# A bidirectional mLSTM and pooling block: the forward pass in a new order, y transposed by DMA, the pooled map folded into a weight, and the convolution in 64x64 matmuls

**Profile.** How to read it: one execution, slowest core, us unless ns; L and a number is a source line. 1 busy time by engine, 2 the same in 40 slices (tenths; PEclk the granted TensorE clock), 3 DMA queues, 4 the chain that set the end, 5 groups by cost and what they waited for, 6 DMA issues and landing times.

```text
span 1826.5 us, 33771 instructions; the slowest of 8 cores (1815.7 to 1826.5 us)
## 1 busy us (share of the span) xinstructions
PE 1728.6 (95%) x10034; PEld 913.9 (50%) x10034; DVE 859.2 (47%) x2293; ACT 765.8 (42%) x1656; POOL 468.9 (26%) x659
## 2 busy tenths in 40 slices
PE   4899999999999999998879999999999999999986
PEld 3445655656555444443434456565565554444432
DVE  4346757575564311113661575675746642111134
ACT  5565555555443211113444655555554432111122
POOL 3103213031222032323650030221303111332234
PEclk9999999999999999998999999999999999999999
DMA  7520413223113724424872131141231081442247
GB/s 195 121 36 13 59 19 43 34 40 55 24 25 34 83 24 46 47 23 112 262 226 43 21 44 25 25 59 18 42 47 24 13 92 25 46 47 24 23 144 225
DMA packets 177454, 114.54 MB, mean 63 GB/s; under 512 B 104960, under 2 KB 164480, under 8 KB 177280
## 3 DMA queue, kind: packets, MB, share of 16 engines
q0 software_dynamic: 127920, 51.42, 24.6%
q1 hardware_dynamic: 49360, 60.97, 11.4%
HBM read 138.62 MB, written 16.78 MB: 85 GB/s over the span
## 4 chain that ended last, share of the span: by engine, by line
PE 84%; DMA 5%; issue 4%; DVE 4%; POOL 2%; ACT 1%; SPq 0%; POOLq 0%; DVEq 0%; ACTq 0%
PE ps_u L376 34%; PE ps_b L376 22%; PE ps_n L376 12%; PE ps_p L376 6%; PE ps_s L376 5%; DMA xin<-x 3%; PE ps_y L376 3%; DVE yo L1113 2%; DMA wv<-w_in 1%; PE ps_n L601 1%; PE ps_y L431 1%; POOL rso L1263 1%; POOL yo L1268 1%; DVE diag L899 1%; ACT L676 1%
## 5 line engine op out<-in xcount | busy, mean ns | idle before, releaser
L376 PE MATMUL ps_u<-xT,wqk 128*128 128x512 bf16 x1024 | 243.2, 384 | 9.7 <-ACT qkt L676 7.1
L376 PE MATMUL ps_b<-wog,xT 128*128 128x512 bf16 x1024 | 241.9, 379 | 0.0
L1244 POOL TENSOR_TENSOR mgT<-tA,tB 128x512 bf16<-128x512 f32 x64 | 80.9, 1264 | 324.8 <-DVE tB L1100 324.8
L969 DVE SCALAR_TENSOR_TENSOR cst<-cst,gx,ps_p 128x512 f32<-128x512 f32 x168 | 125.5, 747 | 80.1 <-PE ps_p L376 70.1
L1201 POOL TENSOR_SCALAR cbf<-cst,gx 128x512 bf16<-128x512 f32 x120 | 83.2, 694 | 308.4 <-DVE cst L969 282.1
L376 PE MATMUL ps_u<-qkpre,diag 128*128 128x512 bf16 x640 | 157.3, 378 | 1.7 <-ACT qkt L676 1.0
L376 PEld LDWEIGHTS ps_u<-xT,wqk 128*128 128x128 bf16 x1024 | 99.7, 99 | 112.4 <-issue 17.4
L376 PEld LDWEIGHTS ps_b<-wog,xT 128*128 128x128 bf16 x1024 | 96.8, 98 | 102.0
L701 ACT CAST qkpre<-ps_u 128x512 bf16<-128x512 f32 x128 | 74.8, 585 | 134.9 <-PE ps_u L376 134.9
L676 ACT ACTIVATE tgs<-ps_b 128x256 f32<-128x256 f32 x256 | 84.4, 381 | 58.8 <-PE ps_b L376 57.2
L1098 DVE SCALAR_TENSOR_TENSOR tA<-tA,ps_u 128x512 f32<-128x512 f32 x32 | 22.0, 687 | 184.6 <-ACT tA L676 184.6
(11 more groups left out here) (208 smaller groups left out, 3307.8 us busy)
## 6 DMA issues: line engine op xcount, KB each, us to landing
xin<-x SPq DMA_DIRECT2D x32, 512.0 KB, 7.3
xre<-x SPq DMA_DIRECT2D x32, 512.0 KB, 5.4
y<-yo SPq DMA_DIRECT2D x32, 512.0 KB, 3.7
wqk<-w_in POOLq DMA_DIRECT2D x16, 512.0 KB, 7.6
wog<-w_in POOLq DMA_DIRECT2D x16, 512.0 KB, 7.4
w<-w_in POOLq DMA_DIRECT2D x32, 256.0 KB, 5.7
wv<-w_in POOLq DMA_DIRECT2D x8, 512.0 KB, 5.7
wza<-w_in POOLq DMA_DIRECT2D x8, 512.0 KB, 5.7
```

Source lines behind the costliest of these rows:

```text
L376: ins = e.matmul(out, l, r, start=(i == 0), stop=(i == n - 1))
L969: e.scalar_tensor_tensor(cst32[:, n % 2, :, :], cst32[:, (n - 1) % 2, :, :], gxs(GK, 0 if fwd else 1, H % NH, i), src, ALU.mult, ALU.add). ...
L1244: e.tensor_tensor(mgT[:, oc, g * 512:(g + 1) * 512], tA[:, k, :], tB[:, k, :], ALU.add).then_inc(g_mg, 1)
```

**Old kernel.**

| | before |
|---|---|
| median of 3 runs | 1838.34 us (1831.56 to 1872.21) |
| the profiled execution's own time | 1828.36 us |
| its span (slowest core; all: 1815.7 to 1826.5) | 1826.5 us |
| granted TensorE clock, mean of a core | 0.989 to 0.992 |
| TensorE (PE) busy | 1728.6 us (95%) |
| VectorE (DVE) busy | 859.2 us (47%) |
| ScalarE (ACT) busy | 765.8 us (42%) |
| GpSimd (POOL) busy | 468.9 us (26%) |
| chain that ended last | PE 84%, DMA 5%, issue 4%, DVE 4%, POOL 2%, ACT 1% |

**Task.**

```python
D_MODEL = 1024; SEQ = 2048; BATCH = 16; MLSTM_HEADS = 4; HEAD_DIM = 256; CHUNK = 128
h = rms_norm(x, norm_pre_g)
u_a, z_a, q, k, v, o, z_b, gates, g_a, g_b = split(h @ w_in)
# branch A: 4 channel groups, windows 2/4/8/16 over the sequence
pooled = multiscale_pool(u_a)                      # window mean minus the token
mixed = einsum('bsgc,gcd->bsgd', pooled, pool_mix_w)
y_a = (mixed * pool_scale) * silu(z_a)
# branch B: depthwise conv of width 5 over the sequence, then a chunked recurrence per direction
q, k = split(silu(centred_depthwise_conv(concat([q, k]), conv_qk_w, conv_qk_b)))
#   per chunk:  num = (scores * d) @ v + inter_scale * q @ c_state
#               den = sum(scores * d) + inter_scale * q @ n_state
#               h   = num / max(|den|, exp(-m));   c_state = keep * c_state + add * (k * w)^T v
hb = mlstm(q, k, v, fwd) + flip(mlstm(flipped, bwd))
y_b = hb * rsqrt(mean(hb * hb) + EPS) * mlstm_norm_g * sigmoid(o) * silu(z_b)
merged = sigmoid(g_a + b_merge[0]) * (y_a @ w_proj_pool) + sigmoid(g_b + b_merge[1]) * (y_b @ w_proj_mlstm)
out = x + rms_norm(merged @ w_out, norm_post_g)
```

**Patch.**

- The convolution's diagonals are 64x64. A pair of channel blocks is done at once, each tap by four matmuls, one for each quarter of the array, into the halves of both unit banks. The units are dealt out anew over the steps: one in each step of `pass1`, one in every second step of `pass2`.
- `pool_mix_w` is multiplied into the pooling input's weight once, in 16 steps of the first `pass1`, stored to a buffer in HBM and loaded from there; the per-tile map and its evacuation are gone.
- y goes to channel order by a DMA transpose; the norm's gain is multiplied into the projection weight.
- The numerators take three PSUM banks in turn instead of two, scores are made a step ahead, and the order in VectorE's step is new.

```diff
@@ build: which unit stands in which step
+    starts = [k for k, u in enumerate(units) if u[0] == "Q" or u[1] % 2 == 0]
+    in_step = {}
+    for i, k in enumerate(starts):
+        in_step[i if i < NT else NT + 2 * (i - NT)] = (k,) if units[k][0] == "Q" else (k, k + 1)
...
+        ps_na, ps_nb, ps_nc = (ps_n[:, i * 512:(i + 1) * 512] for i in range(3))
+        ps_nf = (ps_na, ps_nc)
...
@@ sync: y by DMA
+            def y_channels(H, t):
+                n, h = H * NT + t, H % NH
+                if n == 0:
+                    e.wait_ge(fo_st, 64)
+                e.wait_ge(v_y, n + 1)
+                e.dma_start_transpose(out=ybT[:, 2 * h:2 * h + 2, t * 128:(t + 1) * 128], in_=yb[:, n % 4, :]).then_inc(yt_ld[n % 4], 16)
...
@@ tensor: unit
-                    mm(out, [(diag[:, ci, j, :], qkpre[:, slot_of[ci], g * 512 + j:g * 512 + j + 512]) for j in range(5)]).then_inc(p_un, 1)
+                    e.wait_ge(a_un, n)
+                    e.wait_ge(a_un, H * NU + place(H, ("Q", ci + 1, min(g + 1, NG - 1))) + 1)
+                    for j in range(5):
+                        col = slice(g * 512 + j, g * 512 + j + 512)
+                        for oh in range(2):
+                            for ih in range(2):
+                                rows, s = slice(ih * 64, ih * 64 + 64), (oh + ih) % 2
+                                ins = e.matmul(ps_unit[ih][oh * 64:oh * 64 + 64, :], diag[rows, ci + s, j, :], qkpre[rows, s, col],
+                                               start=(j == 0), stop=(j == 4))
+                                if j == 4 and oh == 1:
+                                    ins.then_inc(p_un, 1)
...
+            def fold(i):
+                p, kb = i // 4, i % 4 * 2
+                if i == 0:
+                    e.wait_ge(fo_ld, 32)
+                if i >= 1:
+                    e.wait_ge(a_fo, i)
+                for b in range(2):
+                    ins = mm(ps_b[:, b * 256:(b + 1) * 256], [(wut[:, 2 * p + c, (kb + b) * 128:(kb + b + 1) * 128], mixb[:, 2 * p + c, :]) for c in range(2)])
+                ins.then_inc(p_fo, 1)
...
@@ tensor: pass2
                     mm(ps_b, [(xT[:, c, tc_], wog[:, c, :]) for c in range(8)]).then_inc(p_b, 1)
+                    if t < NT - 1:
+                        scores(H, t + 1)
                     e.wait_ge(v_sp, 2 * n + 2)
-                    e.wait_ge(v_h, n)
+                    if n >= 2:
+                        e.wait_ge(v_h, n - 1)
...
-                    mm(ps_na[:, 0:257], pf)
+                    mm(ps_nf[t % 2][:, 0:257], pf)
+                    e.wait_ge(a_tmp, n)
...
-                        scores(H, t + 1)
                     if h + 1 < NH:
-                        unit(H + 1, NT + t)
+                        for k in in_step.get(NT + t, ()):
+                            unit(H + 1, k)
                     else:
                         u_unit(sq, NT + t)
-                    y_slot(H, t)
...
@@ tensor: second, the pooled branch
-                        for oh in range(2):
-                            mm((ps_u1, ps_s)[oh], [(wmx[:, 2 * p + kc, oh * 128:(oh + 1) * 128], plT[:, u % 2, kc, :]) for kc in range(2)]).then_inc(p_mx, 1)
...
@@ vector: pass2
-                    y_evac(H, t)
+                    if t < NT - 1:
+                        weigh(H, t + 1)
                     e.wait_ge(p_num, n + 1)
...
-                    chain(e.scalar_tensor_tensor(dd[:, k2], den, -1.0, clv, ALU.mult, ALU.max))
-                    chain(e.tensor_tensor(dd[:, k2], dd[:, k2], den, ALU.max))
+                    e.scalar_tensor_tensor(dd[:, k2], den, -1.0, clv, ALU.mult, ALU.max).then_inc(v_da, 1)
+                    e.wait_ge(a_b, n_b(sq, h, True, t) + 1)
+                    y_tile(H, t)
+                    e.wait_ge(v_da, n + 1)
+                    e.tensor_tensor(dd[:, k2], dd[:, k2], den, ALU.max).then_inc(v_db, 1)
+                    e.wait_ge(v_db, n + 1)
                     e.reciprocal(rr[:, k2], dd[:, k2]).then_inc(v_rr, 1)
                     if t < NT - 1:
                         state(H, True, t)
-                        weigh(H, t + 1)
+                    e.scalar_tensor_tensor(gst[:, t % 6, :], tgs[:, 0, :], 1.0, tgs[:, 1, :], ALU.add, ALU.mult).then_inc(v_g, 1)
+                    if t + 2 < NT - 1:
+                        k_scale(H, True, t + 2)
                     e.wait_ge(a_tmp, n + 1)
...
-                    e.scalar_tensor_tensor(hst[:, t % 6, :], ps_nb[:, 0:256], rr[:, k2, 1, :], tmp[:, k2, :], ALU.mult, ALU.add).then_inc(v_h, 1)
-                    e.wait_ge(a_b, n_b(sq, h, True, t) + 1)
-                    e.scalar_tensor_tensor(gst[:, t % 6, :], tgs[:, 0, :], 1.0, tgs[:, 1, :], ALU.add, ALU.mult).then_inc(v_g, 1)
...
-                    y_tile(H, t)
-                    if t + 2 < NT - 1:
-                        k_scale(H, True, t + 2)
+                    e.scalar_tensor_tensor(hst[:, t % 6, :], ps_nf[k2][:, 0:256], rr[:, k2, k2, :], tmp[:, k2, :], ALU.mult, ALU.add).then_inc(v_h, 1)
```

More of the change, by code:

```diff
@@ L100, in build, with both @@
     y_d = dt("y", [NSEQ, S, D], F32, "ExternalOutput")
-    units = []
-    for kind, ci in (("Q", 2), ("Q", 3), ("C", 2), ("Q", 0), ("C", 3), ("Q", 1), ("C", 0), ("C", 1)):
-        units += [(kind, ci, g) for g in range(NG)]
-    unit_at = {u: k for k, u in enumerate(units)}
-    units0 = [("Q", ci, 0) for ci in (2, 3)]
+    def both(kind, c0, g):
+        return [(kind, c0, g), (kind, c0 + 1, g)]
+    units = both("Q", 2, 0)
+    for g in range(1, NG):
+        units += both("Q", 2, g) + both("C", 2, g - 1)
+    units += both("Q", 0, 0) + both("C", 2, NG - 1)
+    for g in range(1, NG):
+        units += both("Q", 0, g)
+    for g in range(NG):
+        units += both("C", 0, g)
+    unit_at = {u: k for k, u in enumerate(units)}
+    starts = [k for k, u in enumerate(units) if u[0] == "Q" or u[1] % 2 == 0]
+    in_step = {}
+    for i, k in enumerate(starts):
+        in_step[i if i < NT else NT + 2 * (i - NT)] = (k,) if units[k][0] == "Q" else (k, k + 1)
+    units0 = both("Q", 2, 0)
     for g in range(1, NG):
-        units0 += [("Q", 2, g), ("Q", 3, g), ("C", 2, g - 1), ("C", 3, g - 1)]
-    units0 += [("C", ci, NG - 1) for ci in (2, 3)] + [("Q", ci, g) for ci in (0, 1) for g in range(NG)] + [("C", ci, g) for ci in (0, 1) for g in range(NG)]
+        units0 += both("Q", 2, g) + both("C", 2, g - 1)
+    units0 += both("C", 2, NG - 1) + [("Q", ci, g) for ci in (0, 1) for g in range(NG)]
+    for g in range(NG):
+        units0 += both("C", 0, g)
     unit0_at = {u: k for k, u in enumerate(units0)}
-    UNDER = {5: 1, 6: 1, 9: 1, 10: 1, 11: 1, 12: 1, 13: 1, 14: 1, 15: 1}
+    UNDER = {5: 1, 6: 1, 9: 1, 10: 1, 11: 2, 13: 1, 14: 1, 15: 2}
     K0 = sum(UNDER.values())
@@ L257, in bank @@
             return es.enter_context(nc.psum_tensor(name, [128, n], F32))
[L258 to L261, removed]
+        ps_n = bank("ps_n", 1536)
+        ps_s = bank("ps_s"); ps_b = bank("ps_b"); ps_u0 = bank("ps_u0"); ps_u1 = bank("ps_u1"); ps_p = bank("ps_p")
+        ps_na, ps_nb, ps_nc = (ps_n[:, i * 512:(i + 1) * 512] for i in range(3))
+        ps_s, ps_b, ps_u0, ps_u1, ps_p = (b[:, :] for b in (ps_s, ps_b, ps_u0, ps_u1, ps_p))
+        ps_nf = (ps_na, ps_nc)
         ps_unit = (ps_u0, ps_u1)
-        ps_bw = (ps_p, ps_nb)
-        ps_xt = ((ps_b, ps_y), (ps_u1, ps_y))
+        ps_bw = (ps_p, ps_s)
+        ps_xt = ((ps_b, ps_nc), (ps_u1, ps_nc))
         ps_v0 = (ps_s, ps_p)
+        ps_pool = ((ps_na, ps_nb), (ps_u1, ps_s))
         ps_ot = ((ps_b, ps_u0), (ps_na, ps_nb))
-        ps_f2 = ((ps_b, ps_u0, ps_u1, ps_y), (ps_s, ps_p, ps_na, ps_nb))
+        ps_f2 = ((ps_b, ps_u0, ps_u1, ps_nc), (ps_s, ps_p, ps_na, ps_nb))
         def sem(name):
@@ L289, in build @@
         p_nn = sem("p_nn"); v_nn = sem("v_nn"); p_pp = sem("p_pp"); v_pp = sem("v_pp"); a_cb = sem("a_cb"); g_cf = sem("g_cf")
[L290 to L294, removed]
+        p_s = sem("p_s"); v_sp = sem("v_sp"); p_num = sem("p_num"); v_da = sem("v_da"); v_db = sem("v_db"); v_rr = sem("v_rr"); a_tmp = sem("a_tmp"); v_h = sem("v_h")
+        a_hs = sem("a_hs"); g_rh = sem("g_rh"); v_g = sem("v_g"); v_y = sem("v_y")
+        yt_ld = [sem("yt_ld%d" % i) for i in range(4)]; g_w3 = sem("g_w3")
+        p_ut = sem("p_ut"); a_ut = sem("a_ut"); p_pl = sem("p_pl")
+        p_za = sem("p_za"); a_za = sem("a_za"); v_ya = sem("v_ya")
         p_f2 = sem("p_f2"); a_f2 = sem("a_f2"); v_f2 = sem("v_f2"); g_mg = sem("g_mg")
@@ L307, in gxs @@
         def gxs(which, dr, h, i):
-            return gx[:, which, dr, h, i:i + 1]
+            return gx[:, 2 * which + dr, h, i:i + 1]
         GK, GW, GA, GS, GC = range(5)
@@ L345, in k_tokens @@
                                           in_=qkt[H % 2][:, 2 + j, g * 512:(g + 1) * 512]).then_inc(kt_ld[g], 16)
+            def y_channels(H, t):
[4 more added lines that the diff above has]
```

(73 more changed lines are left out.)

185 lines of the change are left out of this document (80 added, 105 removed).

**Outcome.** New time over old: 0.9977, so close to no change.

The kernel after takes 1827.42 us (median of 20 runs), the kernel before 1831.32 us (20 runs beside them). The ratio is 0.9977, with a 95% interval of 0.9967 to 0.9986: 4 us faster, which is next to nothing for a change after which TensorE is busy 63 us less. Runs in which one die was disturbed (up to 2065 us) are left out of the ratio.

A forecast was written before the change was run, and what follows sets the result against it. TensorE was taken to bound the kernel, busy 1728.6 of 1826.5 us. Terms of -30, -17, -15, +7, +6 and 10 us for weight loads made about -39 us on some 1834 us: 1795 us predicted, range 1755 to 1832 us.

The forecast's parts named there:

- The folded map: Pooled branch: folding removes 128 matmuls of 512 columns that stand on the path; all 30 us should come back.
- The folding: Multiplying the map into the weight adds 64 matmuls of 256 columns, costing about 7 us.
- The y transposes: TensorE's y transposes, 35.2 us busy but overlapping their neighbours, give about half when removed: 17 us.
- The convolution in the forward passes: Pairs take 1.3 to 1.6 instead of 2.5 us, but a second path limits the gain to 10 to 20 us.
- the prediction's own 3.3 and 0.47 us: Forward step: 3.3 us from numerator to the carried state's cast's end, plus 0.47 us yb product; forecast 3.6 to 3.7 us.
- Ten microseconds: Allowance of 10 us in the sum for weight loads of the small 64x64 matmuls.
- The opening convolutions stall: 6 us back.: Opening: a pair needs both banks free, so the convolutions there stall, costing 6 us.

**Why the prediction was wrong.**

The main cause of the small outcome is that the new convolution costs TensorE less and the kernel more. It works on a pair of channel blocks at once, in a burst of 20 small matmuls, so a pair needs both PSUM banks that the pieces of projection and convolution (the units) share, and the freshly evacuated inputs of both blocks. TensorE waits for ScalarE at this hand-over. Where head 0's own projection and convolution stand alone, nothing hides that: TensorE idles 1.6 of 2.9 us from pair to pair, its idle time in the opening of the second sequence goes from 12.4 to 22.9 us, and its granted clock there from 0.93 to 0.86. The two openings and head 0's two backward passes became 29.0 us longer, of which 5.9 us are the folding. With the convolution alone put back the kernel took 1804.65 us, against 1827.42 us; with the 64x64 matmuls kept and only head 0's units reordered and spread over more banks it took 1806.91 us. The second run shows that in the openings the hand-over is at fault, not the shape.

Point by point, with the means over the cores:

- The folded map was to give 30 us. The pooled branch is 27.1 us shorter, about 1.3 us of which are 24 of the y transposes that also stood there (0.06 us each from start to start). Near enough.
- The folding was to cost 7 us; 15 of its 16 steps cost 5.9 us. Near enough.
- The y transposes, moved to the DMA, were to give 17 us. With the old convolution back and everything else of the change in place, all passes but head 0's backward ones were together 8.2 us shorter than before; with the 1.3 us of the pooled branch that is 9.5 us. The new order and the third bank are in that figure too. The term was nearly twice too large.
- The convolution in the forward passes was to give only 10 to 20 us, as a chain of numerator, reciprocal, state and cast, with the yb product put into it, would take over at 3.6 to 3.7 us. The mechanism was right, the length was not: the prediction's own 3.3 and 0.47 us make 3.8 us, and the 0.14 us from the cast's end to the next numerator were left out. The chain is 3.87 us, and the passes of heads 0 to 2 gave 9.1 us in all. With a single block of five full matmuls back in each of these steps they took 3.87 us too. With the state moved ahead of the denominators the passes gave 10.7 us more; with 0.17 us taken from VectorE's k product, off the chain, nothing.
- Ten microseconds were set aside for the small matmuls themselves. They cost 5.2 us in the backward passes of heads 1 to 3 (254.4 us, and 249.2 us with the old convolution): the four pairs in a pass cost 1.2 us more than the four single blocks that stood there, 0.3 us a pair, for twice as many blocks. The Trainium skill (TensorEngine Tiling (Array Packing), Key Properties) says that a change between tiling modes drains TensorE. The trace agrees as far as a surcharge goes: a step of these passes with a pair takes 2.45 us, with the old convolution back one with five full matmuls takes 2.23 us; that the switch is what costs is not shown apart.
- "The opening convolutions stall: 6 us back." This step failed. It saw the wait for both banks, but priced it without the wait for the projections in front, without head 0's backward passes, which stand as open to it as the openings, and without the clock that falls behind the idle time. Where 6 us were set down, 23.1 us were measured: 14.0 us in the openings and 9.1 us in head 0's backward passes. Of these 9.1 us, 5.4 us are idle time (against the run with the old convolution); the pairs' own surcharge of 0.3 us and the clock at the start of the second sequence are in the rest.

The sum was to be -39 us. It is -27.1 for the pooled branch, -10.3 for the forward passes, +5.9 for the folding, +23.1 for the pairs in the openings and in head 0's backward passes and +1.1 for the rest, -7.3 us in the mean span (1821.5 to 1814.2 us). The time lies inside the range that was given, but near its upper end: the gain is a fifth of the forecast one in the spans and a tenth in the medians.

Left open: the granted clock in the opening of the second sequence stayed at 0.89 (mean over the cores) with the units reordered and spread, though the stage's time was already below that of before. In that run, head 0's backward pass of the second sequence is 5.5 us longer than before (34.2 against 28.7 us). TensorE idles 4.9 us in it, 2.6 us of that for inputs and 2.3 us for banks, against 1.0 us before, and the pairs' surcharge makes up most of the remainder. What the new order and the new banks each gave was not run apart, nor were the y transposes by DMA undone by themselves, nor the state's move and the repaired opening put together.

**What to carry to other kernels.**

Packing two results into one burst of matmuls nearly halves TensorE's time for them (1.20 against 2.16 us here) and doubles the banks that the burst holds at once: ask for every place where the burst stands who empties the banks meanwhile, and where nothing else is there to run, alternate between two sets of banks or keep the unpacked form. Where TensorE is busy throughout, the packed form pays (a pair cost 0.3 us more than one single block, for two blocks). Before counting on time that is taken from TensorE inside a loop, add up the loop's carried chain (what one pass through the loop hands to the next) engine by engine, with the signals between them; here it allowed 0.05 us of the 1.1 us taken out of a step. Don't put work into a chain to fill its bubbles without checking that the bubble is as long as the work.

**What the runs showed of the hardware that was not expected.**

- Four matmuls of 64x64 on different quarters start within 0.02 us of each other, and of these, two at a time stream different data through the same 64 rows of the array; 20 of them with 512 columns take 1.20 us to the next matmul where 5 full ones take 1.08 us.
- VectorE's k product (bf16, SBUF to SBUF) takes 0.28 us alone and 0.73 us when it starts behind the beginning of GpSimd's cast, ending just after it (301.86 to 302.59 us, the cast 301.78 to 302.51 us). With the yb product behind the state it took 0.28 us inside the cast, and the cast then took 0.90 instead of 0.73 us and VectorE's next product, with two SBUF inputs, 0.83 instead of 0.42 us. There the yb product, also with two SBUF inputs, had begun 0.25 us before the cast (295.63 and 295.88 us). The Trainium skill (SBUF — State Buffer, SBUF: two separate sides) says that the two engines share a pair of ports, which one of them holds for a whole instruction; the first of these traces agrees, and in the second VectorE got through while the cast was under way.
